# Token sum of the former expert pair: between the even expert's two products, or behind its second product

**Trace summary.** The page is one execution under the profiler, slowest core; times in us unless marked ns, Lnnn a source line. Parts: engine busy times, 40 slices in busy tenths (PEclk is TensorE's granted clock), DMA queues, the critical chain, the costliest instruction groups (busy, mean ns, idle before and its releaser), DMA issues.

```text
span 1272.6 us, 18242 instructions
## 1 busy us (share of the span) xinstructions
PE 1153.6 (91%) x7046; PEld 614.1 (48%) x7046; DVE 390.0 (31%) x719; ACT 291.2 (23%) x522; POOL 19.3 (2%) x41
## 2 busy tenths in 40 slices
PE   8999999989899999988889898989898989888895
PEld 7998878985344343433333342433333333333331
DVE  4788477764303202020202120220202020202025
ACT  5686444335210111101010101011010101010101
POOL 1000020000000000000000000000000000000000
PEclk9999999999999999999999998999999999999998
DMA  9645576866989999999999999999999999999993
GB/s 293 213 126 175 164 240 217 327 222 254 392 323 417 417 418 418 417 418 417 417 417 418 417 418 415 417 418 417 419 417 418 418 418 417 418 417 418 417 417 143
DMA packets 118348, 456.90 MB, mean 359 GB/s; under 512 B 10408, under 2 KB 49336, under 8 KB 85312
## 3 DMA queue, kind: packets, MB, share of 16 engines
q1 hardware_dynamic: 115440, 446.03, 88.4%
q0 software_dynamic: 2864, 10.26, 2.5%
HBM read 450.30 MB, written 5.95 MB: 359 GB/s over the span
## 4 chain that ended last, share of the span: by engine, by line
PE 48%; DMA 22%; SPq 18%; DVE 5%; issue 4%; ACT 3%; DVEq 0%; ACTq 0%
DMA gu_w<-in_moe_w_gu 21%; PE pool L572 15%; PE pool L860 14%; SPq L396 11%; PE pool L897 8%; SPq L391 7%; PE ub L820 3%; PE ob L876 2%; PE ub L876 1%; ACT arena L1148 1%; ACT wh L931 1%; DVE wl L1183 1%; PE pool L890 1%; DMA dn_w<-in_w_in 0%; PE ub L800 0%
## 5 line engine op out<-in xcount | busy, mean ns | idle before, releaser
L860 PE MATMUL pool<-gu_w,arena 128*64 128x512 f32 x2048 | 466.0, 599 | 38.0 <-DMA gu_w<-in_moe_w_gu 37.2
L860 PEld LDWEIGHTS pool<-gu_w,arena 128*64 128x64 f32 x2048 | 140.0, 137 | 345.5 <-issue 220.4
L1618 DVE TENSOR_SCALAR arena<-pool 128x512 f32<-128x512 f32 x32 | 22.1, 691 | 746.4 <-PE pool L860 746.4
L897 PE MATMUL pool<-dn_w,arena 128*64 128x512 f32 x1024 | 228.4, 599 | 21.6 <-ACT arena L1148 21.6
L572 PE MATMUL pool<-xh,wh 128*128 128x264 f32 x568 | 165.3, 291 | 7.5 <-DVE xl_most L1176 5.5
L572 PE MATMUL pool<-xh,wl 128*128 128x264 f32 x568 | 162.1, 285 | 0.0
L897 PEld LDWEIGHTS pool<-dn_w,arena 128*64 128x64 f32 x1024 | 71.0, 137 | 158.4 <-issue 129.1
L572 PE MATMUL pool<-xl_most,wh 128*128 128x264 f32 x497 | 142.4, 287 | 0.0
L1143 ACT ACTIVATE arena<-arena 128x512 f32<-128x512 f32 x32 | 20.2, 630 | 495.6 <-DVE arena L1618 495.6
L572 PEld LDWEIGHTS pool<-xh,wh 128*128 128x128 f32 x568 | 108.6, 191 | 14.6 <-issue 11.8
L572 PEld LDWEIGHTS pool<-xh,wl 128*128 128x128 f32 x568 | 108.2, 190 | 0.0
(11 more groups left out here) (304 smaller groups left out, 715.2 us busy)
## 6 DMA issues: line engine op xcount, KB each, us to landing
gu_w<-in_moe_w_gu SPq DMA_DIRECT2D x256, 1024.0 KB, 19.4
dn_w<-in_moe_w_down SPq DMA_DIRECT2D x256, 512.0 KB, 21.1
dn_w<-in_w_in SPq DMA_DIRECT2D x24, 1024.0 KB, 5.6
dn_w<-in_w_branch SPq DMA_DIRECT2D x8, 1024.0 KB, 5.4
gu_w<-in_state_gla POOLq DMA_DIRECT2D x8, 512.0 KB, 6.6
out_gla_sample<-gu_w POOLq DMA_DIRECT2D x8, 512.0 KB, 4.6
dn_w<-in_w_o SPq DMA_DIRECT2D x4, 1024.0 KB, 6.5
arena<-in_xT SPq DMA_DIRECT2D x2, 528.0 KB, 5.4
```

Of the source, the lines that this page charges most:

```text
L860: last = mm(out, xg[:, k, j * CAP:(j + 1) * CAP], gu_w[:, k, cols], start=False, stop=(k == NB - 1))
L897: last = mm(DOWN[s * CAP:(s + 1) * CAP, :], act_t[:, k % 4, k // 4 * CAP:(k // 4 + 1) * CAP], dn_w[:, k, s * HF:(s + 1) * HF], start=(k == ...
```

**Starting point.**

| What | Value |
|---|---|
| median of 3 runs | 1278.03 us (1274.79 to 1280.13) |
| profiled execution: its time / its span | 1274.64 us / 1272.6 us |
| TensorE matmul busy | 1153.6 us, 91% of the span |
| VectorE / ScalarE busy | 390.0 us (31%) / 291.2 us (23%) |
| read and written over the span | 456.90 MB, mean 359 GB/s |
| first products (line 860), 2048 matmuls | 466.0 us, 599 ns each |
| second products (line 897), 1024 matmuls | 228.4 us, 599 ns each |
| VectorE add into the running sum (line 1605) | 704 ns each |
| VectorE copy of turned weights (line 1597) / weights times picks (line 1609) / one hot (line 1559) | 422 / 551 / 242 ns each |

**Task.**

```python
def expert_block(args):
    e, tok = args
    xb = x_pad[tok]
    hgu = xb @ moe_w_gu[e] + moe_b_gu[e]          # first product, 1024 x 2048
    gate, up = hgu[:, :D_EXPERT], hgu[:, D_EXPERT:]
    gate = jnp.minimum(gate, SWIGLU_LIMIT)
    up = jnp.clip(up, -SWIGLU_LIMIT, SWIGLU_LIMIT)
    act = (up + 1.0) * gate * jax.nn.sigmoid(SWIGLU_ALPHA * gate)
    return act @ moe_w_down[e] + moe_b_down[e]    # second product, 1024 x 1024
...
y = jnp.zeros((n_tok + 1, d), f32).at[row_tok].add(row_w[:, None] * out.reshape(n_rows, d).astype(f32))
```

**Patch.** On TensorE the turned weights and the eight sum matmuls move from ahead of the even expert's activation transpose to behind its second product, for all pairs but the first. On VectorE the copy of the turned weights moves from between the clips and the activation's products to behind the activation, just ahead of the adds. The first pair stays as it was, and so does the last pair's own code behind the sum.

```diff
+            def scatter(it, first=False):
+
+                pe.wait_ge(wpicked, it + 1)
+                pe.wait_ge(scat_read, it * 5 + 1)
+                if first:
+                    pe.wait_ge(xt_read, NB)
+                turn_weights(scat_done)
+                pe.wait_ge(eo_ready, it * 2 + 1)
+                for d in range(4):
+                    pe.wait_ge(scat_read, it * 5 + 2 + max(d - 1, 0))
+                    for x in range(2):
+                        last = mm((SCAT, SCAT2)[d % 2][:, x, 0:T], eo[:, (2 * d + x) * P:(2 * d + x + 1) * P],
+                                  swT, start=True, stop=True)
+                    last.then_inc(scat_done, 1)
...
-                    if j == first:
-                        pe.wait_ge(wpicked, it + 1)
-                        pe.wait_ge(scat_read, it * 5 + 1)
...
+                    if first and j == 1:
+                        scatter(it, True)
...
                         last.then_inc(dn_used, 1)
+                    if j == 0 and not first:
+                        scatter(it)
                     if final and j == 0:
                         pe.wait_ge(wpicked, it + 2)
                         pe.wait_ge(scat_read, it * 5 + 6)
...
-                    if j == 0 and not first:
-                        turned_weights(it)
                     v.wait_ge(gclip, n + 1)
                     v.wait_ge(gu_read, n + 2)
                     me.done(stt(tbuf, ubuf, 1.0, gbuf, ALU.add, ALU.mult))
...
                     elif j == 0 and not first:
+                        turned_weights(it)
                         add_scattered(it)
                         weights_of(slice(E - 2, E) if final else bass.ds(pair * 2, 2))
```

**Predicted.** Expert weight transfers were to set the pace until the last pair, then TensorE's chain. With nothing lost or gained in the loop and about 4 us in the last pair, 1278.0 + 4 = 1282; predicted 1281.5 us, range 1277 to 1286.

**After the run.** New time over old: 1.0075, so slower.

| | before | changed |
|---|---|---|
| median of 12 runs | 1277.01 us (1269.98 to 1280.13) | 1286.96 us (1280.39 to 1289.30) |
| ratio, 95% interval | | 1.0075, 1.0059 to 1.0092 |
| profiled execution: time / span | 1274.64 / 1272.6 us | 1289.30 / 1287.3 us |
| mean granted TensorE clock of the span | 0.987 | 0.957 |

The ratio says that the changed kernel is slower by about 9.6 us; the two medians differ by 9.95 us. The profiled execution of the changed kernel is one of its longest, so the traces differ by 14.7 us. 5.0 us of that lie ahead of the first pair that was changed (the first product of the second pair starts at 373.17 in place of 368.17 us), in a stage that both kernels share; its length differs from launch to launch, by up to 7 us between the five traces of this document.

The account below looks back on a forecast made before the run.

Parts of the forecast that it names:

- The transfers: From about 380 us until the last pair, expert weight transfers set the pace, at 417 GB/s and a DMA share of 1.02.
- the longer work of a pair: In each pair, the gap ahead of the even second product gives TensorE about 2.6 us more.
- the shift of the last pair: Last pair: its own transposes start at 1230.5 in place of 1226.33, moving expert 31's first product and all behind by about 4 us.
- less than its waits for weights, and the transfers keep their rate: nothing is lost or gained there: Pairs before the last: 2.6 us more TensorE work fits within some 3.2 us of weight waits, so no time changes.
- The named way to a slower kernel: Transfers run out of free buffers as TensorE's slack is smaller than read: 1 us lost in each of 15 pairs, 1297 us.
- 4.4 said: Last pair: the even expert needs 4.4 us from first product's end to second product, in place of 7.0 us.
- 5.3: The sum costs about 5.3 us behind the second product: transposes 0.6, copy with handover 0.6, matmuls 4.1.
- 1.5: Last pair's own transposes wait 1.5 us: VectorE's last add 0.70, product with the picks 0.55, and handovers.

**Why the prediction was right in the last pair and wrong in the loop.**

The prediction was 1281.5 us with a range of 1277 to 1286, and 86% on a change within 0.5%. Measured were 1286.96 us and 1.0075 (1.0059 to 1.0092): slower, as the point forecast leaned, but outside the range and past the half per cent. The transfers, the longer work of a pair and the shift of the last pair came out near what was said; the clock was no term of the sum.

**Main cause: the opened gap lets TensorE's clock fall in every pair.** The sum used to stand between the first and the second product of the even expert and kept TensorE at work while VectorE and ScalarE made the activation. With the sum moved behind the second product TensorE is idle for 2.88 us ahead of the transposes and 0.68 us behind them. In stretches of 60 us the granted clock then reads 0.94 to 0.97 where it read 1.00. It is a mean over two levels: in the last pair the second product starts at 0.50 (1.2 GHz) and is at 1.00 (2.4 GHz) from 1229 us on. The second product behind the gap takes 8.42 to 10.01 us in place of 7.09 us. With nothing changed but five matmuls of a constant in that gap, the clock was 1.00, the second product 7.09 us, and the whole ratio fell from 1.0075 to 1.0033 (1.0018 to 1.0049): about 5.4 us of the 9.6 us are the clock's, in the loop and the last pair together. The remaining 4.2 us are the longer way through the last pair.

**The step that failed: "less than its waits for weights, and the transfers keep their rate: nothing is lost or gained there".** The prediction counted the gap as 2.6 us of idle time and set it against some 3.2 us per pair in which TensorE waits for weights. The count of the gap was good: where TensorE alone sets the pace, a pair takes 54.83 us in the kernel before and 57.20 us with the changed order and the gap filled, so at full clock, 2.4 us more. What was left out is the work behind the gap at half clock. Most pairs of the changed kernel take 58.5 to 60.2 us, and the mean of 14 pairs is 59.63 us (834.81 us from 373.17 to 1207.98 us; one of them holds a stop of 3.3 us near 788 us with a slower first product behind it, about 5 us together, which the other kernels have in like size; without it the mean would be an estimated 59.3 us).

The weights of a pair need about 60.25 us, the distance from pair to pair in the kernel before while it waits for them. The prediction also had the transfers set the pace from about 380 us on, but the kernel before waits for no block until 539.88 us: both kernels enter the loop with TensorE behind the transfers. Before, it gained 60.25 - 54.83 = 5.4 us per pair, was level at about 540 us and waited for blocks from then on. At 59.63 us it gains 0.6 us per pair and never gets level: its list of waits has no wait of a first product for weights at all. So TensorE comes out of the loop late, 848.76 us in place of 844.04 us, and all that follows is late with it, although the transfers kept their 417 to 418 GB/s as predicted. At 57.20 us a pair, with the gap filled, it did get level and waited for weights again, 14.0 us over 26 times. The named way to a slower kernel was the wrong one too: it had the transfers run out of free buffers.

The Trainium skill, page "TensorE: Matmul & The Clock Gate", section "HAM oscillation — how this bites in real kernels", describes this: a loop in which TensorE stands idle once per round has its clock cut again in every round, and the matmuls behind the gap pay. The trace agrees in that, with 8.42 to 10.01 us in place of 7.09 us behind each even gap. The waits of the page's example are about 3 to 5 us long; here idle times of 2.88 and 0.68 us with four short transposes between them were enough.

**The last pair: predicted about 4 us, measured 3.66 us at full clock.** With nothing to hide it, the sum now stands in the way of the last pair's own transposes. The terms came out near what was said: the second product starts 4.16 us behind the first (4.4 said), the sum takes 5.13 us behind it (5.3), and the pair's own transposes wait 1.33 us for VectorE's last add and product (1.5). The chain lost 4.99 us there in the profile, 1.33 us of it again the second product at 8.42 in place of 7.09 us. With only the last pair put back into the old order the kernel took 1280.93 us, ratio 1.0042 (1.0025 to 1.0060), so the last pair's share of the 1.0075 is about 4 us.

**Sum.** With both undone, the gap filled and the last pair in the old order, while 14 pairs kept the new order, the kernel took 1278.12 us, ratio 1.0012 (0.9992 to 1.0032): no resolved rest. In the traces the loop takes 844.51 us then, 844.04 us in the kernel before. So at full clock the traces show no cost of the new order in the loop beyond half a microsecond, as the prediction held. In the traces of the kernel before and the changed one the loop lost 4.7 us and the last pair 5.0 us, 9.7 us together, against 9.6 us by the ratio of the runs.

**Left open.** The traces of the three further kernels (gap filled, last pair in the old order, both) show the very last second product, behind the odd expert's gap of the last pair, at 9.66 to 9.99 us with a clock of about 0.7; those of the kernel before and of the changed kernel show it at 7.11 us. That gap is the same in all five: idle times of about 1.4, 0.4 and 0.7 us with transposes between them. One trace of each does not tell whether this varies from launch to launch or comes with the edits. It would also blur the comparison of the three further kernels by up to 3 us, more than the rest of 0.12%, about 1.5 us.

**What to carry to other kernels.**

When work is moved out of a gap of TensorE, count two things: the idle time that opens, and what the matmuls behind it cost if the clock falls in it. The second can turn slack on paper (57.2 us of work under 60.25 us of transfers) into almost none (59.6 us), although DMA rate and share look unchanged. A pace a little under that of the transfers is not yet hidden, since an engine that enters the loop late must also have time to catch up; look for its waits for the weights, and if they are gone, it is the one that sets the end.

**What was not expected of the hardware.**

An idle time of 2.88 us ahead of four short transposes and 0.68 us behind them was enough to have the granted clock at 0.94 to 0.97 in the stretches of the loop, while between the same two products of the kernel before 1.37 us of idle, and in the filled gap 0.45 us, with the same 0.68 us behind it, left it at 1.00. Yet the odd gap of the last pair, with no single idle time over 1.4 us, had a fallen clock behind it in three traces of five. The cost differs from gap to gap at the same idle time: 8.42, 8.78 and 9.79 us for the same second product, and pairs of 58.65 and 60.18 us one after the other. The spread shows in the launches: the twelve of the changed kernel have mean clocks of 0.957 to 0.966 and times of 1289.3 to 1280.4 us, the lowest clock with the longest time.
